# A decode step with paged attention: the value-page loads move from GpSimd's program to SyncE's, and GpSimd joins one more stage barrier

### Which function is being tuned?

```python
k_past = jnp.take(cache_k_sb, page_table, axis=0).reshape(DB, past_len, H_SB, HEAD_DIM)
v_past = jnp.take(cache_v_sb, page_table, axis=0).reshape(DB, past_len, H_SB, HEAD_DIM)
o_sb_s = sb_sample(qa_s, ka_s, va_s, k_past, v_past, sb_logit_bias)
# sb_sample: z = q k^T * scale + bias over all pages; w = stick_breaking_weights(z); out = w v
kc = jnp.concatenate([state_k_win, kd_s], axis=1)
vc = jnp.concatenate([state_v_win, vd_s], axis=1)
outs_s, lses_s = dilated_sample(qd_s, kc, vc, n_buf)
# also returned: kc[:, n_buf + T - keep_s:], vc[:, n_buf + T - keep_s:]   (window state, moved by 4 rows)
```

### What was edited?

The value pages' loads leave GpSimd's program and enter SyncE's: all 8 slots at step 0 of a turn, the other 8 pages two at a time at steps 7 to 10. The weighing starts at step 8 in place of 6, with two pages at each step; the sums and the exponential come one step earlier. GpSimd keeps only the two small copies of each turn. Stage 4 is taken out of `WITHOUT_POOL`, so GpSimd drains and waits at its end as the others do.

```diff
--- before.py
+++ after.py
@@ -248,7 +248,7 @@
 
 
         over = sem("stage_over")
-        WITHOUT_POOL = (1, 4)
+        WITHOUT_POOL = (1,)
         stage = {}
 
         def end_stage(eng):
@@ -846,7 +846,7 @@
 
         HT = H * DT
         SW = PAGES * HT
-        SUMS_AT, EXP_AT, PV_AT = 4, 5, 6
+        SUMS_AT, EXP_AT, PV_AT = 3, 4, 8
         TOP_AT, EXP_W_AT, NORM_AT, TURN_W_AT, OUT_W_AT = 2, 3, 4, 5, 6
         KEYS_AT, ROWS_AT, STORE_AT = 9, 10, 11
         WK = NW * P
@@ -915,8 +915,7 @@
             return not (isinstance(b, int) and b >= DB - 1)
 
         def values_at(step):
-            first, steps = step - PV_AT, PAGES - PV_AT
-            return range(PAGES * first // steps, PAGES * (first + 1) // steps) if PV_AT <= step < PAGES else ()
+            return range(2 * (step - PV_AT), 2 * (step - PV_AT) + 2) if PV_AT <= step < PAGES else ()
 
         @part("sp")
         def _(sp):
@@ -932,20 +931,31 @@
                 sp.wait_ge(sem("dw_out"), b + 1)
                 window(sp, b, 1, vw, "vw_in")
 
-            def keys(b, j):
+            def load(b, j, cache, to, free, name):
                 g = PAGES * b + j
                 page = sp.value_load(pages_sb[0:1, bass.ds(g, 1)], min_val=0, max_val=N_POOL - 1)
-                sp.wait_ge(sem("page_turned"), g + 1)
-                sp.dma_start(k_page[j % K_SLOTS], cache_k[bass.ds(page, 1)].rearrange("o p c -> (o p) c"))\
-                    .then_inc(sem(f"k_page_{j % K_SLOTS}"), 16)
-
-            def turn(b, pages):
+                sp.wait_ge(sem(free), g + 1)
+                sp.dma_start(to[j % len(to)], cache[bass.ds(page, 1)].rearrange("o p c -> (o p) c"))\
+                    .then_inc(sem(f"{name}_{j % len(to)}"), 16)
+
+            def keys(b, j):
+                load(b, j, cache_k, k_page, "page_turned", "k_page")
+
+            def values(b, j):
+                load(b, j, cache_v, v_page, "values_used", "v_page")
+
+            def turn(b, pages, before):
 
                 for s in range(PAGES):
                     if s < PAGES - K_SLOTS and pages:
                         keys(b, K_SLOTS + s)
                     if s >= PAGES - K_SLOTS and pages and not (isinstance(b, int) and b == DB - 1):
                         keys(b + 1, s - (PAGES - K_SLOTS))
+                    if before:
+                        for j in range(V_SLOTS) if s == 0 else values_at(s + 1):
+                            v = j if s == 0 else j + V_SLOTS
+                            if v < PAGES:
+                                values(b - 1, v)
                     if s == 1 and more(b):
                         window_keys(b + 1)
                     if s == ROWS_AT and more(b):
@@ -959,11 +969,11 @@
             for j in range(K_SLOTS):
                 keys(0, j)
             window_values(0)
-            turn(0, True)
+            turn(0, True, False)
             with sp.Fori(0, DB - 2) as i:
-                turn(i + 1, True)
-            turn(DB - 1, True)
-            turn(DB, False)
+                turn(i + 1, True, True)
+            turn(DB - 1, True, True)
+            turn(DB, False, True)
 
         @part("pe")
         def _(pe):
@@ -1145,25 +1155,13 @@
 
         @part("pool")
         def _(pool):
-            def values(b, j):
-                g = PAGES * b + j
-                page = pool.value_load(pages_sb[0:1, g:g + 1], min_val=0, max_val=N_POOL - 1)
-                pool.wait_ge(sem("values_used"), g + 1)
-                pool.dma_start(v_page[j % V_SLOTS], cache_v[bass.ds(page, 1)].rearrange("o p c -> (o p) c"))\
-                    .then_inc(sem(f"v_page_{j % V_SLOTS}"), 16)
-
-            pool.wait_ge(sem("pages_in"), 16)
-            for b in range(DB + 1):
-                if b < DB:
-                    pool.wait_ge(sem("dw_scores"), b + 1)
-                    pool.tensor_copy(q_b, q_wide[:, :, b:b + 1, :].rearrange("p c o n -> p (c o) n"))\
-                        .then_inc(sem("q_b_ready"), 1)
-                    pool.wait_ge(sem("quad_scored"), QUADS * b + 2)
-                    pool.tensor_copy(q_page.rearrange("p (h t) -> p h t", h=H), q_s["sb"][:, :, b * DT:(b + 1) * DT])\
-                        .then_inc(sem("q_page_ready"), 1)
-                if b >= 1:
-                    for j in range(PAGES):
-                        values(b - 1, j)
+            for b in range(DB):
+                pool.wait_ge(sem("dw_scores"), b + 1)
+                pool.tensor_copy(q_b, q_wide[:, :, b:b + 1, :].rearrange("p c o n -> p (c o) n"))\
+                    .then_inc(sem("q_b_ready"), 1)
+                pool.wait_ge(sem("quad_scored"), QUADS * b + 2)
+                pool.tensor_copy(q_page.rearrange("p (h t) -> p h t", h=H), q_s["sb"][:, :, b * DT:(b + 1) * DT])\
+                    .then_inc(sem("q_page_ready"), 1)
 
         @part("act")
         def _(act):
```

### What does the profiler show before the change?

One profiled execution on the slowest core, in us unless ns is written; L12 is line 12 of the kernel. 1 busy time (PEld: TensorE's weight loads), 2 busy tenths in 40 slices (PEclk: granted clock), 3 DMA queues, 4 the chain that ended last, 5 costly groups with the idle time before them and its releaser, 6 DMA issues.

```text
span 2294.5 us, 38030 instructions
## 1 busy us (share of the span) xinstructions
PE 2109.1 (92%) x13433; PEld 1748.4 (76%) x13433; DVE 1458.4 (64%) x3054; ACT 881.4 (38%) x1327; POOL 478.2 (21%) x521
## 2 busy tenths in 40 slices
PE   7998994888888899989997999999999999999995
PEld 7997773545543599557686889899898998999894
DVE  4252431332323376799896787777877778777777
ACT  3223842555541222336464333333333333333332
POOL 0002010122222100000001443333333333333330
PEclk9999986999998999999999999999999999999998
DMA  3234986999977711334466999999999999999981
GB/s 125 90 94 165 332 265 213 321 340 337 338 286 247 250 56 38 94 100 160 153 253 225 354 342 304 322 317 316 307 308 313 320 316 308 303 313 319 319 284 67
DMA packets 240018, 568.74 MB, mean 248 GB/s; under 512 B 26571, under 2 KB 105068, under 8 KB 238258
## 3 DMA queue, kind: packets, MB, share of 16 engines
q1 hardware_dynamic: 156754, 294.63, 37.9%
q0 software_dynamic: 83168, 272.86, 34.2%
HBM read 528.68 MB, written 105.12 MB: 276 GB/s over the span
## 4 chain that ended last, share of the span: by engine, by line
PE 73%; DVE 8%; issue 7%; DMA 4%; POOLq 4%; ACT 2%; POOL 1%; SPq 0%; DVEq 0%; ACTq 0%
PE psum L2107 22%; PE psum L2098 17%; PE psum L406 8%; PE psum L1602 5%; PE psum L1881 5%; PE psum L2088 4%; POOLq L260 3%; PE psum L1904 3%; PE psum L1462 3%; DMA sample<-in_cache_v_sb_dram 2%; PE psum L992 1%; DVE gate_table L1830 1%; PE psum L1587 1%; DMA sample<-in_cache_k_sb_dram 1%; PE psum L1003 1%
## 5 line engine op out<-in xcount | busy, mean ns | idle before, releaser
L2107 PE MATMUL psum<-expert_parts 128*128 128x512 f32 x2304 | 549.9, 394 | 0.8 <-DVE expert_parts L2226 0.8
L2107 PEld LDWEIGHTS psum<-expert_parts 128*128 128x128 f32 x2304 | 426.5, 188 | 87.2 <-DVE expert_parts L2226 1.7
L2098 PE MATMUL psum<-h_parts,expert_parts 128*128 128x384 f32 x2304 | 444.0, 341 | 2.9 <-DVE expert_parts L2221 1.5
L2098 PEld LDWEIGHTS psum<-h_parts,expert_parts 128*128 128x128 f32 x2304 | 402.7, 189 | 10.9 <-issue 1.8
L2168 ACT ACTIVATE expert_parts<-peer 128x1024 fp32r<-128x1024 f32 x128 | 135.8, 1061 | 359.5 <-PE psum L2107 327.2
L2221 DVE TENSOR_TENSOR expert_parts<-psum,expert_parts 128x512 fp32r<-128x512 f32 x192 | 132.8, 691 | 144.8 <-ACT expert_parts L2162 144.8
L2264 DVE SCALAR_TENSOR_TENSOR kept<-experts,kept 128x1024 f32<-128x1024 f32 x160 | 204.9, 1280 | 8.5 <-DMA experts<-in_peer_v_dram,kept 3.2
L2073 POOL DMA_INDIRECT experts<-in_peer_v_dram,kept x160 | 183.1, 1144 | 70.1 <-issue 47.5
L1881 PE MATMUL psum<-h_whole,gate_table 128*128 128x384 f32 x512 | 181.3, 498 | 10.5 <-ACT gate_table L1933 10.5
L406 PE MATMUL psum<-projection_parts 128*128 128x256 f32 (+1 forms) x1440 | 173.8, 282 | 3.8 <-DVE projection_parts L512 3.8
L406 PEld LDWEIGHTS psum<-projection_parts 128*128 128x128 f32 (+1 forms) x1440 | 169.8, 174 | 5.9 <-issue 3.9
(11 more groups left out here) (284 smaller groups left out, 2913.5 us busy)
## 6 DMA issues: line engine op xcount, KB each, us to landing
peer<-in_peer_v_dram SPq DMA_DIRECT2D x128, 512.0 KB, 5.1
peer<-in_peer_u_dram SPq DMA_DIRECT2D x96, 512.0 KB, 5.7
sample<-in_cache_k_sb_dram SPq DMA_DIRECT2D x128, 256.0 KB, 5.2
sample<-in_cache_v_sb_dram POOLq DMA_DIRECT2D x128, 256.0 KB, 5.5
gates_dram<-gate_table SPq DMA_DIRECT2D x12, 2048.0 KB, 7.2
experts<-gates_dram SPq DMA_DIRECT2D x32, 768.0 KB, 6.7
out_dram<-in_state_k_win_dram POOLq DMA_DIRECT2D x6, 4088.0 KB, 45.9
out_dram<-in_state_v_win_dram POOLq DMA_DIRECT2D x5, 4088.0 KB, 56.9
```

Source lines behind the costliest of these rows:

```text
L2098: last = pe.matmul(bank(6)[:, 0:ND], lhsT=u_t[s][:, a, k, :], rhs=h1_r[:, b, k, 0:ND], start=(k == 0 and n == 0), stop=(k == KD - 1 and n ...
L2107: last = pe.matmul(bank(2 * t + half), lhsT=weight[s][:, a, t * P:(t + 1) * P], rhs=v_r[s][:, b, half * 512:(half + 1) * 512], start=(firs ...
```

### What were the times without the change?

| | us |
|---|---|
| median of 3 runs | 2302.55 |
| lowest and highest | 2296.21, 2303.81 |
| profiled execution, its own time | 2296.21 |
| its span in the trace | 2294.5 |
| busy PE / PEld / DVE / ACT / POOL | 2109.1 / 1748.4 / 1458.4 / 881.4 / 478.2 |
| stage 3 (the 8 sequences) | about 376 to 710 |
| stage 4 (output projection, first norm) | about 710 to 779 |

### Did it help?

The kernel now needs 3.4% more time.

The median went from 2301.64 us (4 runs, 2296.21 to 2303.81) to 2379.97 us (4 runs, 2374.14 to 2381.73): 1.034 times the time before, 95% interval 1.031 to 1.037. The profiled execution took 2378.64 us with a span of 2376.8 us, 82.3 us more than before.

A forecast was written before the change was run, and what follows sets the result against it. The prediction took data as the limit of stage 3's turns before and SyncE's issuing after. It summed 2302.5 + 47 (SyncE in the loop) + 18 (barrier) - 3 (last turn) = 2364.5 us, predicting 2364 us, between 2328 and 2395.

The forecast's parts named there:

- The barrier: End of stage 4: GpSimd's drain waits for its last state copy, landing about 799 us, and all engines stand; +18 us.
- SyncE as the limit: Six loop turns of stage 3: SyncE, issuing all 32 pages and two windows, becomes the limit; +47 us.
- The turn: Stage 3 loop: SyncE needs 32 x 1.22 + 2 x 2.8 = 45 us a turn, over the 35.6 us before.
- The slots: Stage 3 loop: eight key pages loaded ahead hide some of 54 us, first waits at step 7 add some; +47 us taken.
- The last turn: Last turn of stage 3: eight value pages GpSimd issued 1.16 us apart; SyncE does this hardly faster; -3 us.
- The limit is the data: Steady turns of stage 3 before: data limits the 35.6 us turn, DMA engines busy 0.96 at 338 GB/s, PE 29.95 us.
- Nothing is gained in the steady turns: Steady turns of stage 3: the bytes stay, so no gain there; only who issues changes.
- The read's price: SyncE's page loads in stage 3: of 1.22 us a page, issue is 0.34 us, the rest index and wait.
- The rival: SyncE's index reads overlap, issuing nearer 0.34 us, and copies land earlier; about 2300 us; chance 0.03 faster, 0.03 same.

### Why the time was near the forecast, and where the sum was off

**Main cause.** Of the 82 us that the change costs in the trace, 65 us are SyncE's in the stage of the 8 sequences (stage 3), and 18 us are GpSimd's drain at the end of the next one. With 32 page loads a turn in place of 16, one every 1.23 us, and two windows at 3.5 us each (what is left of the turn after the pages), it needs 46.4 us a turn, where the turn before took 35.6 us. Its queue, which before waited 50.8 us for free slots between 434 and 640 us, waits for nothing in the loop after, so nothing else can set the pace there, TensorE's lower clock included. With the index reads taken out of SyncE (pages of the same size by position, with the order, the queue and the bytes kept), the kernel took 2325.8 us in place of 2380.0; stage 3 lost 57.5 us of the 65, and the other 7 are what the new steps cost once SyncE is fast, as told below. With two more reads for each key page in the kernel before, and nothing else changed, it took 2366.4 us in place of about 2304.

**The barrier: right.** The forecast was that GpSimd's drain waits for its state copies and that all engines would stand for it, +18 us. Stage 4 grew by 17.7 us; the last copy landed at 861.7 us, the drain ended at 862.1 and TensorE started at 862.1. With GpSimd left out of this one barrier, the changed kernel took 2364.6 us, 18 us less by the ratios.

**SyncE as the limit: right in kind, too small in size.** The sum had 6 x 9 = 54 us for the loop, 7 us of it taken off (net) for the eight key pages loaded ahead, and -3 us in the last turn: +44. Measured were +64.6 us. The 20 us between come from three terms:
- The turn. It was put at 45 us (1.22 us a page, 2.8 us a window); SyncE's own turn is 46.4 us, since a window costs it 3.5 us ((46.4 - 32 x 1.23) / 2). Six times 46.4 - 35.6 is 65 us, not 54.
- The slots. They hid 4 us, not 7: the first two turns took 43.5 and 44.6 us, the others 46 to 47, and the loop grew by 60.7 us in all.
- The last turn. I took 3 us off for it, though only GpSimd's pace was at hand: SyncE starts value pages 1.10 us apart there, GpSimd 1.16. The end of stage 3 in fact grew by 3.6 us. In the seventh turn SyncE issues the eight loads of the output weights, 5.75 us, between pages that are already late; that this is the reason is not shown by a run.

A better reading was at hand: SyncE's waits before leave 35.6 - 8.8 = 26.8 us of work a turn, and 16 more pages at 1.22 us make 46.3 us.

**"The limit is the data" in the turns before: not shown, and not the whole of it.** The forecast read this from a DMA share of 0.96. But in the six turns before TensorE was busy for 180.5 of 213.7 us and stood 29 us for ScalarE and VectorE and only 3.4 us for value pages, and SyncE itself waited for slots that TensorE frees. With the sums one step earlier and nothing else changed, the turn grew by 2.0 us with the same bytes. So TensorE and the transfers were both near their limit. The forecast did not need more: it used the 35.6 us as measured.

**"Nothing is gained in the steady turns": right, but a cost was passed over.** The forecast weighed only who issues. The new steps also cost: put alone into the kernel before, they made it 2329.1 us, with turns of 40.0 us. About half of that is TensorE, which comes to the sums one step earlier, stands 2.7 us for them and then mostly runs two matmuls in 2.05 us in place of 1.10, at a granted clock of 0.50 in place of 1.00. With the early sums alone the turns took 37.6 us. In the changed kernel this cost is hidden behind SyncE: with the sums back at their old step it took 2383.3 us, no less. That it did not spoil the forecast is luck. Had the issuing been cheap it would have shown, as it does without the index reads, where the turn stops at 37.4 us with the same stall of 2.7 us in it; the old steps together with cheap issuing were not tried. The later weighing was not tried alone; its share, 2.4 us of the 4.4, is a difference.

**The read's price.** I put the whole 0.88 us beside the issue's 0.34 us down to index and wait. The index read, with its register work and the check of its bounds, is 0.55 to 0.65 us of it: pages without it start 0.58 us apart, and each further one adds about 0.6 us. The load instruction alone is 0.27 us. The forecast stands, as it used the 1.22 us whole; an expectation built on 0.88 us a read (2390 to 2420 us for two more reads) was too high by 24 us and more.

**The rival,** that SyncE's reads overlap so that it issues near every 0.34 us, is refuted by the 1.23 us between issues with no wait in the loop. The state copies, which were to land earlier with it, landed last at 861.7 us, where 799 us was read for the kernel before.

The Trainium skill, "DMA: Bandwidth & Descriptors", section "Issuing engines are not separate DMA queues", says that issuing from several engines only saves the sequencer's time for starting transfers, usually small beside the transfer. The first half agrees with the traces: without the index reads SyncE's queue alone carries 322 GB/s, beside 338 GB/s in the turn before with two engines issuing. The second half holds here for the issue alone (0.34 us), but not with the index read before it: 16 index reads and issues moved to one sequencer cost 10 us a turn, since 256 KB at 338 GB/s are 0.78 us of data against 1.23 us of SyncE.

### What carries over to other kernels?

Add up an issuing engine's time per turn as for any other engine: its waits in the profile are its spare time, and a page whose address comes from memory costs it the index read with its register work (0.6 us here) and the issue together (1.23 us here). Before an engine joins a barrier, look at what it still has in flight: a drain can last until the last transfer lands. And a cost can hide behind a larger one, so each part of a change is worth a run of its own in the kernel before. A DMA share near 1 does not by itself say that the transfers set the pace: see which engine waits for them.

### What did the runs show of the hardware?

- GpSimd's drain lasted until its last copy had landed: 862.1 against 861.7 us in stage 4, and 70.9 us in stage 2 of the kernel before. None of SyncE's four drains took more than 0.4 us: at the end of stage 3 of the changed kernel it already waited at the barrier from about 769.8 us, while its last page, issued at 769.2 us, landed at 772.2 us.
- GpSimd could start 13 copies of 1 MB and then none for 44 us (787.3 to 831.4 us in the changed kernel), which is why its last copies are issued so late in stage 4.
- After PE had stood for 2.7 us before the sums, two matmuls mostly took 2.05 us at a granted clock of 0.50, the level of 1.2 GHz; after 0.9 us they took 1.10 us at 1.00, that of 2.4 GHz. The one wait does not decide it: with all new steps in the kernel before, one turn of six had the same wait and 1.14 us, and the kernel before had 2.05 us once after only 0.26 us. In one turn of the changed kernel (561 to 608 us), with its waits, the granted clock was 0.86, in one of the kernel before (523.7 to 559.3 us) 1.00, and PE was busy for 35.3 us in place of 30 with the same work.
